# Gate rows by column groups, conv half of the output projection in one stretch, window scans interleaved with mixing

### What is the reference?

```python
sh1, sc1, g1, sh2, sc2, g2 = split(silu(c) @ w_ada + b_ada)      # each a row of 1024
cv, cg, rx, rg = split(modulate(x, sh1, sc1) @ w_in)             # 512 columns each
y_cv = silu(layer_norm(dwconv1d(cv * sigmoid(cg), 31 taps)))
xr = dwconv1d(rx, 4 taps)
for direction in (forward, backward):                            # gates: block-diagonal, 64 wide
    a = exp(-8 * sigmoid(xr @ wa) * softplus(-lam))
    u = sqrt(1 - a * a) * sigmoid(xr @ wx) * xr
    h[direction] = scan(h = a * h + u)                           # starts from the context's state
y_rg = (h[forward] + h[backward]) * gelu(rg)
m = concat(y_cv, y_rg) @ w_out                                   # 1024 x 1024
x = layer_norm(alpha * x + g1 * m)
f = conv_ffn(modulate(x, sh2, sc2))     # up 1024 -> 2 x 2816, 3x3 depthwise, u * gelu(g), down
out = layer_norm(alpha * x + g2 * f)
```

### Which lines change?

The rows g1 and g2 are made as the shift and scale rows were made before: `silu(c)` stands in one column of a 32-column pad, four column groups of TensorE take four k each, ScalarE copies the partial rows to SBUF, and one matmul pair with a constant matrix (1/512) adds the partials and spreads the row over all partitions; the factor 512 / alpha goes into the addition of the bias, which GpSimd has scaled. The weight tiles of g1 get pages that come free earlier and are loaded during the recurrent blocks; those of g2 get pages of their own. The conv half of the output projection runs tile by tile, its first tile ahead of the wait for the last gates. The scans of the window are interleaved with mixing and low parts, group by group, all on VectorE. The high and low parts of the last two tiles of the second half of `w_out` move from VectorE to GpSimd. In the last block VectorE's second pair of taps goes behind the scan, and the split of the conv output ahead of the scan of the block before the last. The addition of the g2 bias moves into the FFN's first step.

```diff
@@ -115,7 +115,10 @@
 X_BUF, ROW_BUF, EARLY_BUF, N_EARLY = 2, 6, 7, 8
 N_ADA_BUF = EARLY_BUF + N_EARLY
-ADA_BUF = [EARLY_BUF + n % N_EARLY for n in range(ADA_COLS)] + [X_BUF + i for i in range(4)] + [0, 1, ROW_BUF] + [0, 1, X_BUF + 3, ROW_BUF] * 2 + [0]
+UP_BUF, XR_BUF, WU_BUF = N_ADA_BUF, N_ADA_BUF + 1, N_ADA_BUF + 3
+N_ADA_BUF += 4
+ADA_BUF = [EARLY_BUF + n % N_EARLY for n in range(ADA_COLS)] + [X_BUF + i for i in range(4)] \
+    + [0, 1, ROW_BUF, UP_BUF] + [0, 1, ROW_BUF, X_BUF + 3] + [XR_BUF, XR_BUF + 1, WU_BUF, UP_BUF]
 QUAD = 4
 N_CHUNK = 4
 CHUNK = D // N_CHUNK
...
@@ -426,17 +430,26 @@
                 s.dma_start(x_raw[q], x_slot[q - 1]).then_inc(x_in[(q - 1) % 2], 16)
             def ada(n):
-                before = [m for m in range(n) if ADA_BUF[m] == ADA_BUF[n]]
+                buf = ADA_BUF[n]
+                before = [m for m in range(n) if ADA_BUF[m] == buf]
                 if n < N_EARLY:
                     s.wait_ge(ada0_mm, N_CHUNK)
-                elif n < ADA_COLS:
+                elif before and buf != UP_BUF:
                     s.wait_ge(row_quad, before[-1] // QUAD + 1)
                 elif before:
-                    s.wait_ge(ada_pe, before[-1] + 1 - ADA_COLS)
-                elif ADA_BUF[n] == ROW_BUF:
+                    s.wait_ge(row_spread, 1)
+                elif buf == UP_BUF:
+                    s.wait_ge(cnorm, 1)
+                elif buf == ROW_BUF:
                     s.wait_ge(w_lo, AT[(W_OUT, 0)])
-                elif ADA_BUF[n] < X_BUF:
+                elif buf < X_BUF:
                     s.wait_ge(input_done, 2)
+                elif buf in (XR_BUF, XR_BUF + 1):
+                    s.wait_ge(input_done, NU)
+                elif buf == WU_BUF:
+                    s.wait_ge(win_scan, 2 * GT)
+                else:
+                    s.wait_ge(h_lo, NB - 2 if buf < X_BUF + 2 else NB - 1)
                 s.dma_start(ada_land[ADA_BUF[n]], w_ada[n]).then_inc(ada_in[ADA_BUF[n]], 16)
             s.dma_start(silu_c[:], c_cols).then_inc(c_in, 16)
...
@@ -481,31 +494,34 @@
                     weights(AT[(W_OUT, q + 1 - OUT_AT)])
                 elif q + 1 - OUT_AT >= GT:
                     weights(AT[(W_OUT2, q + 1 - OUT_AT - GT)])
-            s.wait_ge(h_lo, NB - 1)
-            for n in range(ADA_COLS, ADA_COLS + 4):
-                ada(n)
-            for n in range(ADA_COLS + 4, ADA_COLS + 7):
+                g1 = ADA_COLS
+                if q == OUT_AT:
+                    for n in range(g1 + 4, g1 + 7):
+                        ada(n)
+                elif q == NB - 3:
+                    for n in (g1, g1 + 1, g1 + 2, g1 + 3, g1 + 7):
+                        ada(n)
+            g2 = ADA_COLS + KT
+            weights(AT[(W_OUT2, 2)])
+            ada(g2 + 3)
+            s.dma_start(x_tile, x_tok.rearrange("a p d -> p a d")).then_inc(tok_in, 16)
+            for n in range(g2, g2 + 3):
                 ada(n)
             s.wait_ge(gate_mm, 8 * NU)
             s.dma_start(gate_bias, rows1[:, 0, :]).then_inc(bias1_in, 16)
-            for n in range(ADA_COLS + 7, ADA_COLS + KT):
-                ada(n)
-            for i in range(2, GT):
-                weights(AT[(W_OUT2, i)])
-            s.wait_ge(ada_pe, 3)
-            s.dma_start(x_tile, x_tok.rearrange("a p d -> p a d")).then_inc(tok_in, 16)
-            for n in range(ADA_COLS + KT, ADA_COLS + KT + 4):
-                ada(n)
-            s.wait_ge(win_scan, 2 * GT)
-            s.dma_start(ln_rows, rows1[:, 2:4, :]).then_inc(ln1_in, 16)
-            s.dma_start(tap_w, taps.rearrange("p (n s t) -> p n s t", s=2, t=TAP_N)).then_inc(taps_in, 16)
+            weights(AT[(W_OUT2, 3)])
+            ada(g2 + 4)
+            ada(g2 + 5)
             first = AT[(W_UP, NP)]
             weights(first)
             weights(first + 1)
+            s.wait_ge(win_scan, 2 * GT)
+            s.dma_start(ln_rows, rows1[:, 2:4, :]).then_inc(ln1_in, 16)
+            ada(g2 + 6)
+            ada(g2 + 7)
             s.wait_ge(g1_ready, 1)
             s.dma_start(gate_bias, rows1[:, 1, :]).then_inc(bias2_in, 16)
-            for n in range(ADA_COLS + KT + 4, len(ADA)):
-                ada(n)
+            s.dma_start(tap_w, taps.rearrange("p (n s t) -> p n s t", s=2, t=TAP_N)).then_inc(taps_in, 16)
             for i in range(first + 2, len(TILES)):
                 weights(i)
             s.wait_ge(x1_step, 4)
...
@@ -584,7 +600,7 @@
                     pe.wait_ge(rows_out, 1)
                 for half in range(2):
                     for k in range(h * QUAD, (h + 1) * QUAD):
-                        mm = pe.matmul(ps[quad(k % QUAD), ROW_BANK + half, :], silu_pad[:, k, :],
+                        mm = pe.matmul(ps[quad(k % QUAD), bank + half, :], silu_pad[:, k, :],
                                        ada_land[ADA_BUF[c * KT + k]][:, half * HALF:(half + 1) * HALF],
                                        start=h == 0, stop=h == 1)
                 mm.then_inc(row_quad, 1)
...
@@ -663,16 +679,13 @@
                     mm = pe.matmul(ps[:, bank, 0:WIN], mean_of_group[:], src[:, g, :], start=g == 0, stop=g == GT - 1)
                 mm.then_inc(done, 1)
-            def residual_gate(chunk, bank, pieces_):
-
-                for k in pieces_:
-                    n = ADA_COLS + (chunk == ADA_G2) * KT + k
-                    buf = ADA_BUF[n]
-                    pe.wait_ge(ada_in[buf], 16 * ADA_BUF[:n + 1].count(buf))
-                    for h in range(2):
-                        mm = pe.matmul(ps[:, bank + h, :], c_rep[:, k, :], ada_land[buf][:, h * HALF:(h + 1) * HALF],
-                                       start=k == 0, stop=k == KT - 1)
-                    mm.then_inc(ada_pe, 1)
+            def spread_row(n, bank):
+
+                pe.wait_ge(rows_out, 3 + n)
+                for h in range(2):
+                    mm = pe.matmul(ps[:, bank + h, :], mean_of_group[:], gate_parts[n][:, h * HALF:(h + 1) * HALF],
+                                   start=True, stop=True)
+                mm.then_inc(row_spread, 1)
             all_groups, early, late = range(GT), range(GT // 2), range(GT // 2, GT)
             for u in UNITS_OF[WINDOW]:
...
@@ -697,11 +710,11 @@
                     over_channels(5, conv_sq, cvar_mm)
-            pe.wait_ge(crep_done, 1)
+            pe.wait_ge(pad_ready, 1)
             pe.wait_ge(tap, 12 * (NB - 1) + TAPPED[1])
-            residual_gate(ADA_G1, GATE_BANK, (0, 1))
+            for h in range(2):
+                row_part(2, h, GATE_BANK)
             gates(NU - 1)
-            residual_gate(ADA_G1, GATE_BANK, range(2, KT))
             def out_part(k, tt):
...
@@ -714,20 +727,24 @@
                 return mm
             pe.wait_ge(conv_lo, 2)
-            pe.wait_ge(gate_out, 8 * NU)
-            for k in range(GT):
-                pe.wait_ge(*low_done(AT[(W_OUT, k)]))
+            pe.wait_ge(tap, 12 * NB)
+            for tt in CONV_TILES:
+                if tt == CONV_TILES[1]:
+                    pe.wait_ge(gate_out, 8 * NU)
+                for k in range(GT):
+                    if tt == CONV_TILES[0]:
+                        pe.wait_ge(*low_done(AT[(W_OUT, k)]))
+                    mm = out_part(k, tt)
+                    if tt == CONV_TILES[-1]:
+                        mm.then_inc(out_conv_mm, 1)
+            spread_row(0, GATE_BANK)
+            for k in range(GT, KT):
+                pe.wait_ge(rg_lo, 2 * (k - GT + 1))
+                pe.wait_ge(*low_done(AT[(W_OUT2, k - GT)]))
                 for tt in OUT_TILES:
                     mm = out_part(k, tt)
-                mm.then_inc(out_conv_mm, 1)
-            pe.wait_ge(tap, 12 * NB)
-            for tt in OUT_TILES:
-                for k in range(GT, KT):
-                    if tt == OUT_TILES[0]:
-                        pe.wait_ge(rg_lo, 2 * (k - GT + 1))
-                        pe.wait_ge(*low_done(AT[(W_OUT2, k - GT)]))
-                    mm = out_part(k, tt)
-                mm.then_inc(out_mm, 1)
+                    if k == KT - 1:
+                        mm.then_inc(out_mm, 1)
             for o, tt in enumerate(OUT_TILES):
...
@@ -741,7 +758,8 @@
                         mm.then_inc(turned, 1)
                 if o == 0:
                     pe.wait_ge(ln_product, 1)
-                residual_gate(ADA_G2, OUT_BANK[2], ((0, 1, 2), (3, 4, 5), (6, 7))[o])
+                if o < 2:
+                    row_part(3, o, OUT_BANK[2])
             def down(p):
...
@@ -765,6 +783,8 @@
                         pe.wait_ge(g2_ready, 1)
                     down(p)
                     continue
+                if p == 1:
+                    spread_row(1, OUT_BANK[2])
                 for s in (1, 0):
                     pe.wait_ge(*low_done(AT[(W_UP, s * NP + p)]))
                     if p >= 2:
...
@@ -963,8 +983,15 @@
             decay_tanh(NU - 1)
             decay_exp(NU - 1)
             root(NU - 1)
+
+            def gate_rows_copy(n, bank):
```

(115 more changed lines are left out.)

### What does the profiler show before the change?

The page is one execution under the profiler, slowest core; times in us unless marked ns, Lnnn a source line. Parts: engine busy times, 40 slices in busy tenths (PEclk is TensorE's granted clock), DMA queues, the critical chain, the costliest instruction groups (busy, mean ns, idle before and its releaser), DMA issues.

```text
span 648.8 us, 8485 instructions; the slowest of 8 cores (636.8 to 648.8 us)
## 1 busy us (share of the span) xinstructions
PE 580.9 (90%) x3110; PEld 500.2 (77%) x3110; DVE 530.3 (82%) x911; ACT 309.1 (48%) x516; POOL 315.7 (49%) x195
## 2 busy tenths in 40 slices
PE   5679999999979988889969999999999999999870
PEld 3268879969978977864856698898998988989850
DVE  1551999998977999967888768888888888888887
ACT  2133664179779876965023533433443344334330
POOL 0025788736650451140132485557556665575452
PEclk7579999899989998979979999999999999999985
DMA  8989995011332141166651452434434334344401
GB/s 238 335 264 312 280 304 168 1 66 67 131 132 95 69 127 38 66 176 203 237 177 54 141 194 99 160 117 139 136 130 137 123 131 161 118 138 135 162 2 65
DMA packets 23482, 94.53 MB, mean 146 GB/s; under 512 B 2704, under 2 KB 2832, under 8 KB 21136
## 3 DMA queue, kind: packets, MB, share of 16 engines
q1 hardware_dynamic: 22432, 90.31, 42.5%
q10 hardware_dynamic: 1008, 3.67, 1.7%
HBM read 92.92 MB, written 1.05 MB: 145 GB/s over the span
## 4 chain that ended last, share of the span: by engine, by line
DVE 44%; PE 30%; ACT 10%; DMA 6%; issue 5%; POOL 3%; SPq 1%; DVEq 0%; ACTq 0%; POOLq 0%
DVE work L1476 24%; PE ps L533 15%; DVE work L1458 7%; DMA work<-w_ada 6%; PE ps L711 5%; PE ps L673 4%; PE ps L658 3%; DVE work L1149 2%; ACT work L854 2%; POOL ring L1518 2%; ACT work L1007 2%; DVE work L1192 2%; DVE work L1182 2%; ACT work L847 2%; DVE work L1178 1%
## 5 line engine op out<-in xcount | busy, mean ns | idle before, releaser
L1518 POOL TENSOR_TENSOR ring<-work,ring 128x1024 fp32r<-128x1024 f32 x82 | 201.6, 2470 | 198.8 <-ACT ring L784 158.8
L533 PE MATMUL ps<-x,ring 128*128 128x384 f32 (+1 forms) x1344 | 249.9, 343 | 6.0 <-POOL ring L1518 4.7
L533 PEld LDWEIGHTS ps<-x,ring 128*128 128x128 f32 x1344 | 238.8, 190 | 18.5 <-POOL ring L1518 10.6
L1476 DVE SCALAR_TENSOR_TENSOR work<-ps,work 128x252 f32<-128x252 f32 (+1 forms) x352 | 167.3, 480 | 36.6 <-ACT work L1007 26.4
L533 PE MATMUL ps<-x,keep 128*128 128x260 f32 (+2 forms) x864 | 116.3, 295 | 7.6 <-DVE work L1149 6.8
L533 PEld LDWEIGHTS ps<-x,keep 128*128 128x128 f32 x864 | 113.4, 194 | 9.7 <-issue 8.8
L784 ACT ACTIVATE ring<-work 128x1024 fp32r<-128x1024 f32 x82 | 84.1, 1049 | 30.3 <-DMA work<-w_mix 19.4
L1539 POOL TENSOR_SCALAR work<-work,mod 128x260 f32<-128x260 f32 x64 | 54.5, 867 | 54.9 <-DMA work<-x_slot 54.9
L754 PE MATMUL ps<-ring,x 128*128 128x512 f32 x264 | 67.1, 404 | 8.1 <-POOL ring L1518 7.6
L754 PEld LDWEIGHTS ps<-ring,x 128*128 128x128 f32 x264 | 49.0, 192 | 24.2 <-issue 13.8
L1136 DVE SCALAR_TENSOR_TENSOR work<-ps,pars,work 128x384 f32<-128x384 f32 x100 | 55.2, 609 | 0.8
(11 more groups left out here) (148 smaller groups left out, 562.5 us busy)
## 6 DMA issues: line engine op xcount, KB each, us to landing
work<-w_up SPq DMA_DIRECT2D x44, 512.0 KB, 3.7
work<-w_ada SPq DMA_DIRECT2D x32, 512.0 KB, 10.5
work<-w_mix SPq DMA_DIRECT2D x24, 512.0 KB, 8.1
work<-w_down SPq DMA_DIRECT2D x22, 512.0 KB, 4.2
work<-x_slot SPq DMA_DIRECT2D x8, 1040.0 KB, 6.7
work<-w_ada SPq DMA_DIRECT2D x8, 1024.0 KB, 19.3
work<-gate ACTq DMA_DIRECT2D x7, 512.0 KB, 3.8
work<-rows SPq DMA_DIRECT2D x2, 1024.0 KB, 5.3
```

The lines of the kernel that those rows point to most:

```text
L533: mm = pe.matmul(dst, w[:, a, k * P:(k + 1) * P], x[:, b, k, lo:lo + n], start=k == 0 and i == 0, stop=k == KT - 1 and i == 2)
L1476: v.scalar_tensor_tensor(out=part, in0=z_of(p, s)[:, dr:dr + OWN // GRID_W, at:at + w], scalar=tap_w[:, p, s, k:k + 1], in1=part, op0=ALU. ...
L1518: g.tensor_tensor(hi[:, 1], land[LAND_OF[i]], hi[:, 0].bitcast(F32), ALU.subtract)\
```

### How long did it take before?

| | |
|---|---|
| median of three timed runs | 650.4 us (648.62 to 682.07) |
| span of the profiled execution, slowest core (7) | 648.8 us |
| spans of all cores | 636.8 to 648.8 us |
| busy share of the span | PE 90%, DVE 82%, POOL 49%, ACT 48% |
| mean granted TensorE clock, core 7 | 0.936 |
| last h2 split (FFN input complete), core 7 | 364.74 + 1.23 us from the start |

### What was predicted before the run?

The prediction took VectorE's path between the recurrent blocks and the FFN as the bound, then the first layer norm's chain; 13 us saved and 1.5 lost took 650 to about 638 us, 8 in 10 between 630 and 646.

### Faster or slower?

Faster: a run takes 0.67% less time than it did.

The changed kernel takes 644.29 us (median of 8 runs) against 649.88 us; the ratio of the runs is 0.9933, with a 95% interval of 0.9916 to 0.9951: faster by 0.7%, about 4.4 us, where 12 us were forecast. The two profiled executions are 6.4 us apart, 648.8 and 642.4 us.

The account below looks back on a forecast made before the run.

Parts of the forecast that it names:

- The late weight tiles: Before the last recurrent block: VectorE idles 5.28 us for a late tile and splits two; moved to GpSimd, scans start 15 us earlier.
- the moved taps: In the last recurrent block: they cost VectorE about 2 us, and the last gates can still start near 290 us.
- the 7.19 us: Before the recurrent half of the output projection: TensorE loses 7.19 us on a tile of w_ada.
- The step that failed: From window scans to FFN: last low part near 322 to 325 us, recurrent half near 330, last h2 split near 353.
- GpSimd's collisions with VectorE: In the window's scans and mixing: about 17 to 20 us from first scan to last low part, contention from GpSimd included.
- follow group by group: In the output projection's recurrent half: TensorE follows VectorE's groups, its 18.35 us ending near 330 instead of 348.5.
- the scans' lead: At the window scans: they start near 304 to 305 us, 15 us earlier; 13 us are counted as saved.
- the third transposes' wait behind the g2 products: In the first layer norm: the third transposes no longer wait behind 5.15 us of g2 products.
- The cost in the FFN: In the FFN's first step: the g2 addition (1.22 us) on VectorE and the spreading on TensorE give back about 1.5 us.

### Why was the prediction wrong?

**The late weight tiles were named rightly, but they are not the whole lead.** The prediction said that VectorE, on the path to the recurrent half of the output projection, stood idle for a late weight tile of `w_out` and split two such tiles before the last block, and that the window scans would start about 15 us sooner. On the slowest profiled core they start 13.7 us sooner (305.66 instead of 319.38). With only these two tiles put back on VectorE, and all else of the change kept, it waited 7.49 us for a tile and the kernel took 650.18 us, 1.0033 of the kernel before, instead of 0.9933. With the changed order of loads, then, the change gains nothing without this move. Before, the wait of 5.28 us and the two splits of 3.7 us were 9.0 us on the slowest core. VectorE also stood 3.48 and 2.26 us there for ScalarE's first taps, and it does not in the changed kernel, where the second pair of taps comes behind the scan; the prediction had counted the moved taps as a cost of 2 us. No run moved the taps back alone, so their share of the gain is not shown. A reading was wrong as well: the 7.19 us that TensorE was said to lose on a tile of `w_ada` are the load's own time in the chain, and TensorE stood 3.02 us for it.

**The step that failed lies between the scans and the FFN.** The forecast was that the last low part ends at 322 to 325 us, TensorE's recurrent half near 330, and the last h2 split at 353, 13 us sooner than before. They came at 326.9, 333.7 and 357.7; 8.3 us were left of the 13. Two limits, one behind the other, took the rest: VectorE's collisions with GpSimd, and a loop order that finishes no tile before the last group. They are the main cause of the small gain: with the collisions alone out of the way the last h2 split came 2.8 us sooner, with the loop order alone turned back 0.4, and with both 7.5 (medians of eight cores).

**First limit: GpSimd's collisions with VectorE were sized too low.** The prediction allowed 17 to 20 us from the first scan to the last low part; it took 21.2. GpSimd waits 15.47 us for a bias row that is queued behind other loads and then scales it and splits the two tiles just while VectorE scans and mixes: a sum of 0.56 us took 2.72, a pair of scans 4.06 instead of 1.93. With GpSimd's work there cut to a few columns (the rest of it left out) the stretch took 14.7 us instead of 21.3, medians of eight cores. The Trainium skill, "SBUF — State Buffer", section "Who interferes with whom", says that a VectorE instruction with two SBUF inputs contends with a GpSimd instruction that reads SBUF (the on-chip memory), and that the order of issue decides which of the two waits. The sum that starts at 312.57 beside GpSimd's subtraction of 312.25 to 314.87 and ends at 315.29 agrees.

**Second limit: the loop order of the output projection.** The prediction let TensorE "follow group by group" and saw only the end of all 72 matmuls. With the groups outside, no tile is finished before the last group; the first residual product started at 331.11, 4.2 us after the last low part, and the layer norm's chain, about 19 us from the first residual product to the third normalized tile, could start no sooner. That order alone turned back gave 643.25 us, within the uncertainty of the changed kernel: the first residual product came 2.3 us sooner, but its sum took 3.16 us instead of 1.23, because GpSimd then worked beside it. With GpSimd quiet alone the kernel took 640.85 us, and VectorE stood 6.83 us for TensorE. With both it took 637.61 us, ratio 0.9821. That this is near the forecast 638 us is luck, since part of GpSimd's work is left out there. The forecast had taken for granted that the scans' lead passes through both limits.

**The transposes gave back little.** The prediction counted the third transposes' wait behind the g2 products as saved. It is gone on TensorE, but ScalarE's turned outputs of the second and third tile stand in one row behind the third normalization, so that the last h2 split ends 7.6 us after the third normalized tile, 8.3 before (slowest cores): 0.7 us saved, not the whole wait. ScalarE in the changed kernel:

```profile
350.00 5.70 ACT L1010 ACTIVATE work<-ps,h_bias,h_scale 128x128 f32<-128x128 f32 x16
```

**The cost in the FFN was sized too low on most cores.** The forecast was 1.5 us given back by the g2 row in the first steps. On the slowest profiled cores 8.3 us at the last h2 split are 6.4 at the end, so 1.9 were given back; the median core took 28.7 us from the last h2 split to the fifth middle tap before and 31.8 after, so it gave back 3.1. With the row finished ahead of the FFN that tap came 2.4 us sooner and the kernel took 641.78 us, ratio 0.991: the addition of 1.2 us then stands where VectorE idles, and the low part that took 2.68 us in a collision takes 0.42 again. The forecast had the addition in it and not the collision.

**The base was one core of one execution.** The forecast was read from the slowest core of one execution, which waited longest: before, the scans started 36.0 to 43.0 us after VectorE's first high part of the second half of `w_out`, after, 29.5 on all cores. The median core gains only 0.7 us from that point to its end, the slowest 5.1 (372.4 to 367.3). The time is that of the slowest core, so this gain is real, but it is a gain of the cores that waited longest. Nor was the execution a usual one: its slowest core took 648.8 us, and in nineteen others of the same kernel 644.8 to 648.1; the changed kernel's took 641.9 to 643.9, and 642.4 in the profile. Thus the sum is: 11.5 us forecast (13 less 1.5), 4.7 missing at the last h2 split and 0.4 in the FFN, which leaves the 6.4 us between the two profiles; the measured times are 4.4 us apart, and the other 2.0 go with the long execution that the profile before shows. Why the wait for the tiles differs so much between the cores was not tried.

### What carries over to other kernels?

A lead on one engine is worth what the next limit behind it lets through: list for each hand-over when the first piece that the consumer can use is finished, not when the whole is. Work moved to GpSimd is not free for VectorE: look at what VectorE does at the time when its data lands, and count the collisions at the durations that the trace shows for them. Read a forecast from the spread over all cores, not only from the slowest one.

### What did the runs show of the hardware?

VectorE's operations on two SBUF tensors took two to six times as long while GpSimd subtracted two SBUF tensors: 0.56 to 2.72 us, 1.23 to 3.16, 0.42 to 2.68, and a pair of scans 1.93 to 4.06. GpSimd's scaling, which reads one tensor and took 2.78 to 3.29 us, cost far less: on each of the eight cores one VectorE operation, or one pair of scans, beside it was 0.65 to 0.77 us longer, and what followed took its usual time until GpSimd's next instruction. On core 4 it was a product at 308.21 (1.27 us instead of 0.56), and the pair of scans behind it, at 309.41, took its usual 1.91 us though the scaling lasted from 307.63 to 310.82; on core 6 it was a pair of scans (2.70 us instead of 1.93). The Trainium skill ("SBUF — State Buffer", "Who interferes with whom") calls the ports that the two engines share an exclusive lock. Held for the whole scaling, it would have kept the scans at 309.41 waiting, and there the measurement decides. GpSimd's spans are rough, and why the scaling costs so little stays open.

With the g2 products gone TensorE stands still for 6.24 us ahead of the FFN, and its granted clock falls. The stretches before the FFN and at its start, changed kernel, core 4, and then the kernel before, core 7 (stretch and length in us, then busy time of PE, PEld, DVE, ACT, POOL, then the granted clock; the last two columns are DMA's share and GB/s):

```profile
352.00:358.00 6.00, 0.26 (x1) 0.26 (x2) 4.14 (x5) 6.00 (x14) 0.18 (x1) 0.50 0.00 0
358.00:364.00 6.00, 6.00 (x27) 6.00 (x28) 0.00 (x0) 0.67 (x2) 6.00 (x3) 0.74 0.00 0
```

```profile
361.00:366.00 5.00, 3.91 (x13) 1.65 (x11) 3.37 (x5) 4.79 (x10) 0.00 (x0) 1.00 0.45 170
366.00:371.00 5.00, 4.98 (x28) 4.98 (x29) 3.01 (x2) 0.42 (x1) 4.90 (x2) 1.00 0.00 0
```

The granted clock is at 0.50 (1.2 GHz) in the idle stretch, and the first FFN tile takes 6.1 us until its middle tap (357.74 to 363.83), where it took 4.6 with the clock at 1.00, 2.4 GHz (366.02 to 370.58). In the changed kernel's profile, core 4, this costs nothing at the second middle tap (L1035), since the tap's weight tile lands later still (L804 waits 4.26 us for it):

```profile
368.65 1.06 ACT L804 ACTIVATE ring<-work 128x1024 fp32r<-128x1024 f32 x1 [4.26 <-DMA work<-w_up]
369.62 0.55 ACT L1035 ACTIVATE work<-ps,work 128x256 f32<-128x256 f32 x1
```
